# Another order for the seven down products of a feed-forward block, and for the sums and rests that feed them

### Which function is being tuned?

```python
def rmsnorm(x, g):
    xf = x.astype(jnp.float32)
    y = xf * lax.rsqrt(jnp.mean(xf * xf, axis=-1, keepdims=True) + EPS)
    return (y * g.astype(jnp.float32)).astype(x.dtype)

def swiglu(x, w_gate, w_up, w_down):
    return (jax.nn.silu(x @ w_gate) * (x @ w_up)) @ w_down

def layer(x, ...):
    x = x + 0.5 * swiglu(rmsnorm(x, n_f1), f1_g, f1_u, f1_d)
    ...
```

### What does the change do?

The seven down products run in the order P1, P5, P6, P2, P7, P3, P4 instead of P1, P2, P6, P5, P7, P3, P4. On VectorE the sums T2 and T4 over down weights, which stood ahead of the product that finishes the block "21", are put behind the first four and behind all eight narrow rows' reads. ScalarE and GpSimd make T1's high part and rest where they made T2's, T2's later, and GpSimd's rests of hidden blocks follow another order. What is computed stays the same.

```diff
--- before.py
+++ after.py
@@ -311,13 +311,13 @@
 BLOCK_SLOT = {"S2": (0, 4), "S3": (1, 5), "Z1": (0, 1), "S4": (2, 6), "S1": (3, 7), "Z2": (2, 3), "A11": (8, 9),
               "A12": (10, 11), "A22": (12, 13), "A21": (6, 5)}
 PLAIN_DOWN_OPS = ("B11", "B21", "B12", "B22")
-SEVEN_DOWN_OPS = ("B11", "B21", "B12", "B22", "T2", "T1", "T3", "T4")
+SEVEN_DOWN_OPS = ("B11", "B21", "B12", "B22", "T1", "T2", "T3", "T4")
 HALF_C = KC // 2
 THIRD_ORDER = (2, 1, 0)
 FIRST_DOWN = [(c, 2) for c in range(HALF_C)] + [(c, b) for c in range(HALF_C) for b in (1, 0)] \
     + [(c, b) for c in range(HALF_C, KC) for b in THIRD_ORDER]
 LAST_DOWN = [(c, b) for b in THIRD_ORDER for c in range(KC)]
-SEVEN_DOWN = [("Z", c) for c in range(KC)] + [(p, c) for p in ("P1", "P2", "P6", "P5", "P7", "P3", "P4") for c in range(HALF_C)]
+SEVEN_DOWN = [("Z", c) for c in range(KC)] + [(p, c) for p in ("P1", "P5", "P6", "P2", "P7", "P3", "P4") for c in range(HALF_C)]
 ROW_BANKS, OTHER_BANKS = (0, 1, 2, 4), (6, 7, 3, 5)
 K1, K2 = slice(0, KC // 2), slice(KC // 2, KC)
 GROUPS = FF // (2 * P)
@@ -349,7 +349,7 @@
             self.down = SEVEN_DOWN
             self.highs = ("11", "Z1", "Z2", "22", "S1", "S3", "S2", "12", "S4")
             self.lows = ("Z1", "Z2", "11")
-            self.pool_lows = ("S1", "S3", "S2", "12", "S4", "22")
+            self.pool_lows = ("S1", "S2", "12", "S3", "S4", "22")
         else:
             self.ops += [("d", n) for n in PLAIN_DOWN_OPS]
             self.down = FIRST_DOWN if self.plain else LAST_DOWN
@@ -712,13 +712,12 @@
                 split_lows(g, "u", PAIR_OPS)
                 split_lows(g, "d", ("B11", "B21", "B12", "B22"))
                 mid_low(g, "S1")
-                mid_low(g, "S3")
+                split_lows(g, "d", ("T1",))
+                for name in ("S2", "12", "S3", "S4"):
+                    mid_low(g, name)
                 split_lows(g, "d", ("T2",))
-                mid_low(g, "S2")
-                mid_low(g, "12")
-                mid_low(g, "S4")
                 mid_low(g, "22")
-                split_lows(g, "d", ("T1", "T3", "T4"))
+                split_lows(g, "d", ("T3", "T4"))
             for pair, name in FINAL.ops:
                 w.split_lo(pool, ENDS, pair, name)
             pool.wait_ge(low_done, LOW_BASE[GROUPS])
@@ -804,7 +803,7 @@
                         if c == 0:
                             wait_low(pe, g, "Z2")
                     last_rows(g, c)
-                for p in ("P1", "P2", "P6", "P5", "P7", "P3", "P4"):
+                for p in ("P1", "P5", "P6", "P2", "P7", "P3", "P4"):
                     down_products(g, p)
 
             pe.wait_ge(summed, KC)
@@ -959,10 +958,10 @@
                 mid_high(g, "S1")
                 mid_high(g, "S3")
                 mid_high(g, "S2")
-                split_hi(g, "d", "T2")
+                split_hi(g, "d", "T1")
                 mid_high(g, "12")
                 mid_high(g, "S4")
-                for name in ("T1", "T3", "T4"):
+                for name in ("T2", "T3", "T4"):
                     split_hi(g, "d", name)
 
             for k in range(KC):
@@ -1130,8 +1129,7 @@
                 up_third(g, "Z2")
                 mid_low(g, "Z2")
                 up_sum(g, "22")
-                for t in ("T1", "T2", "T4"):
-                    w.combine(dve, g, "d", t)
+                w.combine(dve, g, "d", "T1")
                 up_whole(g)
                 combine_mid(g, "S1")
                 combine_mid(g, "S3")
@@ -1139,10 +1137,14 @@
                 mid_low(g, "11")
                 up_sum(g, "12")
                 combine_mid(g, "S4")
-                for c in range(KC):
+                for c in range(HALF_C):
                     add_last(g, c)
+                w.combine(dve, g, "d", "T2")
+                for c in range(HALF_C, KC):
+                    add_last(g, c)
+                w.combine(dve, g, "d", "T4")
                 w.combine(dve, g, "d", "T3")
-                for p in ("P1", "P2", "P6", "P5", "P7", "P3", "P4"):
+                for p in ("P1", "P5", "P6", "P2", "P7", "P3", "P4"):
                     add_product(g, p)
 
             def last_group(g):
```

### Where does the old version spend its time?

How to read it: one execution, slowest core, us unless ns; L and a number is a source line. 1 busy time by engine, 2 the same in 40 slices (tenths; PEclk the granted TensorE clock), 3 DMA queues, 4 the chain that set the end, 5 groups by cost and what they waited for, 6 DMA issues and landing times. The chain is left out here.

```text
span 1447.9 us, 25388 instructions; the slowest of 8 cores (1440.1 to 1447.9 us)
## 1 busy us (share of the span) xinstructions
PE 1380.5 (95%) x10012; PEld 1336.6 (92%) x10012; DVE 851.0 (59%) x1619; ACT 521.6 (36%) x937; POOL 567.8 (39%) x508
## 2 busy tenths in 40 slices
PE   3999999999999999999989999998999999999997
PEld 2999999999999999999979999998889988999997
DVE  6764766658485765848576766775766653332211
ACT  5514343333434333343375666411242125212001
POOL 1235656756575665657434322087430012000000
PEclk9999999999999999999989999999999999999999
DMA  6001111011101101110210234384856742389980
GB/s 200 27 30 59 45 44 59 32 57 59 59 30 59 59 30 59 59 59 31 70 50 30 89 97 108 98 227 134 257 164 188 203 143 90 131 274 331 336 268 16
DMA packets 95813, 157.87 MB, mean 109 GB/s; under 512 B 25424, under 2 KB 62672, under 8 KB 95696
## 3 DMA queue, kind: packets, MB, share of 16 engines
q1 hardware_dynamic: 95696, 156.25, 34.3%
HBM read 140.63 MB, written 15.59 MB: 108 GB/s over the span
## 5 line engine op out<-in xcount | busy, mean ns | idle before, releaser
L500 POOL TENSOR_TENSOR ffn_w_lo<-g_w_raw,ffn_w_hi 128x512 fp32r<-128x512 f32 x217 | 289.1, 1343 | 249.7 <-ACT ffn_w_hi L849 246.5
L742 PE MATMUL ffn_bank<-ffn_h,ffn_w_hi 128*128 128x396 f32 x624 | 214.2, 343 | 2.7 <-DVE ffn_h L1024 2.7
L743 PE MATMUL ffn_bank<-ffn_h,ffn_w_hi 128*128 128x396 f32 x624 | 214.5, 344 | 0.0
L744 PE MATMUL ffn_bank<-ffn_h,ffn_w_lo 128*128 128x396 f32 x624 | 213.8, 343 | 0.0
L849 ACT ACTIVATE ffn_w_hi<-g_w_raw 128x512 fp32r<-128x512 f32 x217 | 134.3, 629 | 154.4 <-PE ffn_bank L744 49.3
L1097 DVE SCALAR_TENSOR_TENSOR g_x<-ffn_bank,g_x 128x396 f32<-128x396 f32 (+1 forms) x372 | 170.2, 521 | 8.8 <-PE ffn_bank L202 6.6
L200 PE MATMUL prj_bank<-prj_h,prj_w_hi 128*128 128x396 f32 (+1 forms) x408 | 134.6, 330 | 2.6 <-DVE prj_pre L1667 1.4
L201 PE MATMUL prj_bank<-prj_h,prj_w_hi 128*128 128x396 f32 (+1 forms) x408 | 131.8, 323 | 0.0
L202 PE MATMUL prj_bank<-prj_h,prj_w_lo 128*128 128x396 f32 (+1 forms) x408 | 131.4, 322 | 0.0
L2421 PE MATMUL two_bank<-own_h,late_late_raw 128*128 128x136 f32 (+2 forms) x832 | 122.5, 293 | 6.9 <-DVE dlt_gate L2571 6.6
L742 PEld LDWEIGHTS ffn_bank<-ffn_h,ffn_w_hi 128*128 128x128 f32 x624 | 117.8, 189 | 3.7 <-DVE ffn_h L1024 3.5
(11 more groups left out here) (327 smaller groups left out, 2998.2 us busy)
## 6 DMA issues: line engine op xcount, KB each, us to landing
late_late_raw<-in_w_in SPq DMA_DIRECT2D x56, 512.0 KB, 4.4
g_w_raw<-in_ffn_w_gate SPq DMA_DIRECT2D x22, 512.0 KB, 4.8
g_w_raw<-in_ffn_w_down SPq DMA_DIRECT2D x22, 512.0 KB, 4.7
g_w_raw<-in_ffn_w_up SPq DMA_DIRECT2D x21, 512.0 KB, 4.6
g_w_raw<-in_w_in SPq DMA_DIRECT2D x17, 512.0 KB, 5.6
scratch_kv<-prj_out SPq DMA_DIRECT2D x16, 528.0 KB, 3.1
fin_w_ring<-in_ffn_w_gate SPq DMA_DIRECT2D x16, 512.0 KB, 19.2
fin_w_ring<-in_ffn_w_up SPq DMA_DIRECT2D x16, 512.0 KB, 19.1
```

The costliest lines, as they stand in the source:

```text
L500: pool.tensor_tensor(lo, self.source(g, pair, name), hi.bitcast(F32), ALU.subtract).then_inc(self.lo_done, 1)
L742: pe.matmul(out, w_hi[:, kc, :], hi, start=first and kc == 0, stop=False, skip_group_check=True)
L743: pe.matmul(out, w_hi[:, kc, :], lo, start=False, stop=False, skip_group_check=True)
L744: mm = pe.matmul(out, w_lo[:, kc, :], hi, start=False, stop=kc == KC // 2 - 1, skip_group_check=True)
```

### How fast was the old version?

| what | value |
|---|---|
| time before, median of 3 runs | 1451.63 us (1450.18 to 1466.63) |
| the profiled execution's own time | 1449.73 us |
| its span on the slowest core | 1447.9 us (the cores: 1440.1 to 1447.9) |
| TensorE busy with matmuls | 1380.5 us, 95% of the span |
| VectorE busy | 851.0 us, 59% |
| GpSimd busy | 567.8 us, 39% |
| ScalarE busy | 521.6 us, 36% |
| granted TensorE clock, mean of the cores | 0.990 to 0.994 |

### What was expected?

TensorE was taken to set the pace: 7.9 us of idle less about 1 us given back, plus about 1 us for longer first matmuls, saves 8 us, giving 1443.5 us, with 1439 to 1450 holding it 8 times in 10.

### Faster or slower?

The changed kernel takes 1479.56 us (median of 5 runs, 1473.69 to 1494.35), beside 1466.18 us for the kernel before in 5 runs (1450.18 to 1469.73). The change makes the kernel slower; whether by more than 2%, the interval leaves open. The median span of the full-clock cores is 1444.2 us before (74 spans, from 13 further runs) and 1468.5 us after (36 spans, from the 5 runs), 24.3 us more.

A forecast was written before the change was run, and what follows sets the result against it.

The forecast's parts named there:

- the two old waits: TensorE's idle before P1 (0.51 us) and second-place P2 (0.37 us) in the group at 405 us; both should go.
- VectorE would reach the narrow reads 2.3 us earlier: With T2 and T4 out of VectorE's chain, reads of the eight narrow rows come near 402.8 instead of 405.14.
- P1's reads would start as before, and P6 find its banks in time with 0 to 0.4 us lost: VectorE's reads for P1 start near 408.8, P6 wants their banks at about 409.3; 1 us lost in all.
- The strongest way to a slower end: T2's sum and GpSimd rest arrive over 1.5 us late for P6 in each of nine groups; about 1456 us.

### Why was the prediction wrong?

**The main cause.** The change puts the sums T2 and T4 beside T3, between VectorE's narrow reads and its reads for P1, at the time when GpSimd makes rest after rest. There the three sums take 4.43 us together (1.49, 1.19, 1.75). The first read for P1 comes 6.71 us behind the start of the last narrow matmul (412.85 to 419.56); before it was 3.93 us (404.91 to 408.84). P6 needs P1's banks, and TensorE stops for 1.84 us ahead of it in each of the nine steady groups. Taken as the median span of the cores with a mean granted clock of 0.983 or more, the changed kernel takes 1468.5 us and the kernel before 1444.2 us; the changed kernel with VectorE's sums alone put back took 1451.9 us, and with only T4 and T3 moved behind the reads for P1 1459.0 us.

**That the two old waits would go: half right.** The wait at the second product, for the rest of block "12", went. At P1, the gap behind the start of the last narrow matmul only shrank from 0.79 to 0.41 us, and a new stop of 0.33 us came ahead of P5, whose banks are freed by the four narrow reads behind T2.

**That VectorE would reach the narrow reads 2.3 us earlier: wrong.** It gained 0.38 us against the end of the narrow products (from 0.23 us behind the start of the last narrow matmul to 0.15 us ahead). Taking T2 and T4 out let the product for block "21" start only 2.0 us earlier, because it then waits for TensorE. The sums behind it then grew. S1 (0.96 to 1.19 us) and S3 (0.56 to 1.65 us) came under two GpSimd rests of down weights that had run beside T4 before, and S4 (1.30 to 1.55 us) met GpSimd's rest of T1, which the change puts there: 1.57 us in all.

**That P1's reads would start as before, and P6 find its banks in time with 0 to 0.4 us lost: wrong, and this step turned the sign.** The reads came 2.8 us later against the narrow products. About 1.9 us of that is the gain ahead of the narrow reads that did not come, 0.38 instead of 2.3 us, while both sums now stand behind them. About 1.0 us is the sums' own growth. I priced an instruction at what it took in its old place: T2 took 0.69 us there with GpSimd almost idle, and 1.49 us behind the narrow reads; T3, which stayed, grew from 1.12 to 1.75 us; T4 shrank, from 1.59 to 1.19 us. Together they went from 3.40 to 4.43 us. P6's own time was read wrong as well, though to the other side: it started at 410.73 before, and the two waits less make that about 409.9, not 409.3.

What sets the sums' prices is mostly the neighbour and not the width: cut to 16 of 512 columns, the three sums still took 3.05 us, and T4 and T3 ended 0.04 us behind the GpSimd operation under way. The Trainium skill, page "SBUF — State Buffer", section "Who interferes with whom", says that a VectorE instruction with two SBUF inputs contends with a GpSimd instruction that reads SBUF. By that rule the sums and the rests exclude each other here, and the trace agrees: T4 ends 0.56 us behind one GpSimd operation, T3 0.54 us behind the next, and GpSimd's rest between them took 1.72 instead of 1.29 us. The same section says that VectorE instructions with at most one SBUF input don't contend, outside the 2-port modes; the trace agrees, as four narrow reads, with one input in PSUM, took 1.40 us beside GpSimd's operations, 0.35 us each, where a sum of 16 columns took 0.76 us and more.

**The strongest way to a slower end** was named as T2's rest arriving over 1.5 us late for P6. The place was right, and the agent only in part: the rest was there at 419.09 us, 0.68 us into the stop, and the read for P1 came last and let P6 start at 420.26. Where the reads came in time, T2's rest was what P6 waited for: 0.3 us with T4 and T3 later, 0.89 us with all sums back. The prediction's 0 to 0.4 us for P6 was thus too small for that rest too.

**A term that the sum didn't have: the clock.** In four of the nine groups on the core that I read, TensorE ran its next matmuls behind the long stop at 0.53 us each instead of 0.34. The trace's stretches on this core (stretch, its length, busy time and instructions of each engine, granted clock, DMA share and rate), ahead of and in one of these falls:

```profile
285.10:287.00 1.90, 0.21 (x2) 0.00 (x0) 1.90 (x3) 0.37 (x1) 1.90 (x2) 1.00 0.00 0
287.80:291.30 3.50, 3.50 (x12) 3.48 (x11) 3.50 (x9) 0.39 (x1) 2.11 (x2) 0.51 0.13 42
```

The granted clock of 0.51 is the lower level, 1.2 GHz of 2.4, and what came ahead of it was the 1.84 us stop. Ten matmuls at a pace of 0.33 instead of 0.18 us cost 1.5 us, of which 0.6 us come back, mostly since the wait ahead of the next group falls away: such groups took 67.00 us, the others 66.08. In the kernel before no steady group shows it, nor does the one with T4 and T3 later, whose stops are 0.72 us and less, nor the one with all sums back, whose stops are 0.91 us and less. The page "TensorE: Matmul & The Clock Gate" of the Trainium skill, section "What's actually happening", says that a clock gate halves the array's clock by how busy TensorE has been. The granted clock of 0.51 right behind the stop fits that.

**The sum.** Nine groups at 66.08 instead of 63.73 us are 21.2 us, and four times 0.92 us for the clock 3.7 us: 24.9 us, against the 24.3 us between the two medians. The agreement is a little closer than it should be: the core that I read took 1467.2 us, 23.0 us above the median of before, and the other full-clock cores of that execution show the fall in five groups, not four. The prediction had the order of each engine's work right, and it had wrong how far VectorE's chain would move forward and how long its sums take in their new place.

### What carries over to other kernels?

Before moving an instruction of VectorE with two SBUF inputs, look at what GpSimd does at the place where it goes: beside GpSimd's rests its price here was what was left of the GpSimd operation under way and then 0.04 us (16 columns) to 0.56 us (512 columns). A move off one deadline is a move onto the next: reckon the time of the first instruction behind the new place against what waits for it, here the read for P1 that P6 needs. And work taken out ahead of a wait does not bring the whole of its time: here the chain moved 2.0 us and then waited for TensorE. A stop of TensorE of nearly 2 us can also cost more than itself, since the clock may be at its lower level behind it.

### What did the runs show that I had not expected?

A 128x16 subtraction on VectorE took up to 1.32 us beside a busy GpSimd, nearly twice the 0.69 us of a 128x512 one with GpSimd almost idle. The waiting goes both ways: of GpSimd's rests of a weight operand, one took 1.72 us where it met such a sum and 1.29 us where it didn't. The fall of the clock came behind four of nine stops of the same 1.84 us, in every second group; on the other full-clock cores it was five of nine. Why in those and not in the others, the runs don't settle.
